# Ada weights by feature halves, the first qkv pairs in two halves

**Profiler page.** The page is one execution under the profiler, slowest core; times in us unless marked ns, Lnnn a source line. Parts: engine busy times, 40 slices in busy tenths (PEclk is TensorE's granted clock), DMA queues, the critical chain, the costliest instruction groups (busy, mean ns, idle before and its releaser), DMA issues.

```text
span 1381.5 us, 17282 instructions
## 1 busy us (share of the span) xinstructions
PE 1283.8 (93%) x6449; PEld 616.7 (45%) x6450; DVE 392.9 (28%) x987; ACT 185.0 (13%) x395; POOL 57.8 (4%) x52
## 2 busy tenths in 40 slices
PE   4999989999999999999899999999999998999996
PEld 1888868798853333332233332333333322333322
DVE  1698455642143112111121111211121111211112
ACT  2000203422021001000011000010011000010002
POOL 0210004320000000000000000000000000000000
PEclk8999999999998999999999999999999999999999
DMA  9998540007445999999999999699999999999994
GB/s 374 363 325 293 186 179 1 1 1 272 162 159 223 425 425 428 427 426 426 425 426 427 426 428 425 256 428 428 422 426 427 426 427 425 425 429 426 426 427 201
DMA packets 65525, 471.67 MB, mean 341 GB/s; under 512 B 3997, under 2 KB 4314, under 8 KB 31706
## 3 DMA queue, kind: packets, MB, share of 16 engines
q1 hardware_dynamic: 64672, 469.61, 82.5%
q10 hardware_dynamic: 538, 1.13, 0.3%
q0 software_dynamic: 288, 0.55, 0.2%
HBM read 470.23 MB, written 1.05 MB: 341 GB/s over the span
## 4 chain that ended last, share of the span: by engine, by line
PE 51%; DMA 42%; DVE 3%; SPq 2%; ACT 1%; issue 1%; POOL 0%; DVEq 0%
DMA ring<-in_exp_w_dram 41%; PE bank L1227 17%; PE bank L771 13%; PE bank L1253 6%; PE bank L1127 2%; DMA ring<-in_w_in_dram 2%; PE bank L1198 2%; SPq L477 2%; PE bank L1265 1%; PE bank L1219 1%; PE bank L934 1%; PE bank L1049 1%; PE bank L1033 1%; PE bank L1046 1%; PE bank L816 0%
## 5 line engine op out<-in xcount | busy, mean ns | idle before, releaser
L1227 PE MATMUL bank<-ring,work 128*64 128x512 f32 x2112 | 472.3, 598 | 48.9 <-DMA ring<-in_exp_w_dram 48.7
L1227 PEld LDWEIGHTS bank<-ring,work 128*64 128x64 f32 x2112 | 144.9, 137 | 373.4 <-issue 274.0
L1253 PE MATMUL bank<-ring,work 128*64 128x512 f32 x1056 | 233.9, 595 | 0.0
L771 PE MATMUL bank<-region_h,ring 128*128 128x256 f32 x704 | 156.4, 383 | 3.7 <-DMA ring<-in_w_in_dram 2.5
L771 PEld LDWEIGHTS bank<-region_h,ring 128*128 128x128 f32 x704 | 134.0, 192 | 22.7 <-DMA ring<-in_w_in_dram 2.9
L1253 PEld LDWEIGHTS bank<-ring,work 128*64 128x64 f32 x1056 | 72.8, 137 | 137.5 <-issue 137.5
L728 ACT ACTIVATE work<-work 128x256 f32<-128x256 f32 x66 | 27.5, 416 | 766.1 <-DVE work L1718 766.1
L1718 DVE TENSOR_SCALAR work<-bank 128x256 f32<-128x256 f32 x66 | 27.6, 419 | 347.6 <-PE bank L1227 347.6
L1745 DVE TENSOR_TENSOR work<-bank,work 128x512 f32<-128x512 f32 x33 | 22.8, 692 | 315.6 <-PE bank L1253 315.6
L1198 PE MATMUL bank<-qkv,work 128*64 128x512 f32 x272 | 65.9, 606 | 0.6 <-DVE work L1658 0.6
L1265 PE MATMUL bank<-work 64*128 64x512 f32 x264 | 65.6, 615 | 0.8 <-DVE work L1745 0.8
(11 more groups left out here) (298 smaller groups left out, 891.0 us busy)
## 6 DMA issues: line engine op xcount, KB each, us to landing
ring<-in_exp_w_dram SPq DMA_DIRECT2D x192, 2048.0 KB, 23.7
ring<-in_w_in_dram SPq DMA_DIRECT2D x13, 2048.0 KB, 13.1
ring<-in_ada_w_dram SPq DMA_DIRECT2D x12, 2048.0 KB, 13.7
ring<-in_w_gdn_out_dram SPq DMA_DIRECT2D x2, 2048.0 KB, 10.0
ring<-in_w_out_dram SPq DMA_DIRECT2D x2, 2048.0 KB, 15.3
ring<-in_w_pool_out_dram SPq DMA_DIRECT2D x1, 2048.0 KB, 8.0
region_x<-in_x_dram SPq DMA_DIRECT2D x2, 512.0 KB, 4.3
region_x<-in_x_dram ACTq DMA_DIRECT2D x2, 512.0 KB, 5.7
```

What stands on the lines that cost most here:

```text
L771: mm = nc.tensor.matmul(out_ap, w(k) if w else w_slot(n, j, k), rhs[:, k, :], start=(k == 0), stop=(k == kc - 1))
L1227: mm = nc.tensor.matmul(bank[b][h * SLOTS:(h + 1) * SLOTS, :], xT[:, c % 4, c // 4, :], slot_as(q, 2)[:, i, lo:lo + 512], start=False, sto ...
L1253: mm = nc.tensor.matmul(bank[2][o * SLOTS:(o + 1) * SLOTS, :], actT[:, b, c, h, :], slot_as(4 + b, 2)[:, h, lo:lo + 512], start=(b + h + c ...
```

**Timings so far.**

| what | before |
| --- | --- |
| device time, median of 3 | 1380.12 us (1379.35 to 1383.06) |
| the profiled execution, its time / its span | 1383.45 us / 1381.5 us |
| TensorE busy | 1283.8 us, 93% |
| VectorE busy | 392.9 us, 28% |
| chain that ended last | TensorE 51%, DMA 42% |
| qkv and other 128x256 products of line 771 | 156.4 us in 704 records |

**Task.**

```python
c_act = jax.nn.silu(c)
mod = (c_act @ ada_w[l] + ada_b[l])[:, None, :]
sh1, sc1, gt1, sh2, sc2, gt2 = jnp.split(mod, 6, axis=-1)
h = rmsnorm(x, norm_mix_g[l]) * (1.0 + sc1) + sh1
x = x + gt1 * hybrid_mixer(h, w_in[l], ...)      # h @ w_in: pool, q, k, v, z, gates
h = rmsnorm(x, norm_ffn_g[l]) * (1.0 + sc2) + sh2
x = x + gt2 * moe_ffn(h, ...)                    # top 4 of 32 experts
```

**Modification.** The four Ada chunks are now cut by columns: features 0 to 511 of `sh1` and of `sc1`, and then features 512 to 1023 of each. Each chunk is summed by itself in bank 5, copied, and turned into columns with a constant column `firsts`. The first two qkv chunks are loaded in two halves of four feature groups: the upper halves behind the first two Ada chunks, the lower ones behind all four. The first four qkv pairs are computed in two halves as well, each half waiting for its `hT`; x is turned in two halves; `hT` is written in two halves. From there on each `ada2` chunk stands ahead of its qkv chunk, the `ada2` column sums come one chunk of pairs later, and TensorE runs small products (`keep_warm`) whose result nobody reads.

```diff
@@ -65,7 +65,7 @@
 
 CONST = {}
 _at = 0
-for _name, _w in (("ident", P), ("ones", P), ("causal", P), ("near", P), ("cross", P), ("strict", P), ("before", P),
+for _name, _w in (("ident", P), ("ones", P), ("firsts", 1), ("causal", P), ("near", P), ("cross", P), ("strict", P), ("before", P),
                   ("octs", P), ("lane", OCT), ("off8T", P), ("off16T", P),
                   ("off32T", P), ("off64T", P), ("iota", S + 1), ("row", 1),
                   ("pick", 63), ("qscale", 1), ("count", len(WINDOWS) * 16), ("expert", E), ("sixteen", 2 * HEADS)):
@@ -86,6 +86,7 @@
 
     put("ident", r == q)
     put("ones", 1.0)
+    put("firsts", r[:, :1] % 32 == 0)
     put("causal", r <= q)
     put("near", near)
     put("cross", np.where(q < HALF, -1.0 * ((r > q) & (r < HALF)), 1.0 * near))
@@ -175,7 +176,7 @@
         conv_rows = work[:, 8960:9088]
         ba_strips = work[:, 8960:9216]
 
-        ada_row = qkv[:, 22:24, :].rearrange("p a s -> p (a s)")
+        ada_row = [qkv[:, i:i + 2, :].rearrange("p a s -> p (a s)") for i in (20, 22)]
         ada_sum = region_z[:, :, :].rearrange("p (b a h) s -> p b a (h s)", b=2, a=2)
 
 
@@ -255,7 +256,7 @@
             return bank[i][:, :].rearrange("p (a s) -> p a s", a=2)
 
         def turned(f):
-            return pair((1, 2, 3, 7)[f // 2])[:, f % 2, :]
+            return pair((1, 2, 6, 7)[f // 2])[:, f % 2, :]
 
         def quad(i):
             return bank[i][:, :].rearrange("p (h n) -> p h n", h=HG)
@@ -271,6 +272,7 @@
         fin_in = sem("fin_in")
         out_done = sem("out_done")
         landed = [sem(f"landed{i}") for i in range(RING)]
+        upper_in = [sem(f"upper_in{i}") for i in range(2)]
         used = [sem(f"used{i}") for i in range(RING)]
 
         vec_chain = sem("vec_chain")
@@ -412,18 +414,21 @@
         def slot_as(i, c):
             return ring[:, i, :, :].rearrange("p c n -> p (c n)").rearrange("p (c n) -> p c n", c=c)
 
-        chunks = [("ada", ada_w[0, 2 * P * q:2 * P * (q + 1), 0:2 * D].rearrange("(c p) n -> p c n", p=P))
-                  for q in range(4)]
-        for i in range(6):
-            chunks += [("qkv", cut(w_in, COL_QKV + CW * i)), ("ada2", cut(ada_w, CW * (4 + i)))]
-        chunks += [("ada2", cut(ada_w, CW * 10)), ("pool", cut(w_in, COL_POOL)), ("ada2", cut(ada_w, CW * 11))]
+        chunks = []
+        for half in range(2):
+            ada = [("ada", cut(ada_w, CW * (half + 2 * i))) for i in range(2)]
+            chunks += ada if half else ada + [("qkv", cut(w_in, COL_QKV + CW * i)) for i in range(2)]
+        for i in range(4):
+            chunks += [("ada2", cut(ada_w, CW * (4 + i))), ("qkv", cut(w_in, COL_QKV + CW * (2 + i)))]
+        chunks += [("ada2", cut(ada_w, CW * (8 + i))) for i in range(3)]
+        chunks += [("pool", cut(w_in, COL_POOL)), ("ada2", cut(ada_w, CW * 11))]
         chunks += [("gate0", cut(w_in, COL_GATE + CW * i)) for i in range(2)]
         chunks += [("pool_out", w_pool_out[0].rearrange("(c p) n -> p c n", p=P))]
         chunks += [("z", cut(w_in, COL_Z + CW * i)) for i in range(2)]
         chunks += [("gate1", cut(w_in, COL_GATE + D + CW * i)) for i in range(2)]
         chunks += [("gdn_out", cut(w_gdn_out, CW * i)) for i in range(2)]
         chunks += [("w_out", cut(w_out, CW * i)) for i in range(2)]
-        parts_of = {"ada": 2, "pool_out": 4}
+        parts_of = {"pool_out": 4}
         chunk_no = {}
         for n, (kind, _) in enumerate(chunks):
             chunk_no.setdefault(kind, []).append(n)
@@ -465,7 +470,7 @@
         @block.sync
         def _(sp):
             sp.dma_start(rows[ROW_C:ROW_C + 8, :], c.rearrange("b (r n) -> (b r) n", n=P)).then_inc(c_in, 16)
-            sp.dma_start(consts[:, 0:2 * P], const[:, 0:2 * P]).then_inc(const_in, 16)
+            sp.dma_start(consts[:, 0:2 * P + 1], const[:, 0:2 * P + 1]).then_inc(const_in, 16)
             for t in range(T):
                 sp.dma_start(xt[:, t, :], x[0, t * P:(t + 1) * P, :]).then_inc(x_in, 16)
             for n, (kind, src) in enumerate(chunks):
@@ -474,9 +479,15 @@
                 dst = ring[:, n % RING, :, :]
                 if kind in parts_of:
                     dst = slot_as(n % RING, parts_of[kind])
-                sp.dma_start(dst, src).then_inc(landed[n % RING], 16)
+                if n in chunk_no["qkv"][:2]:
+                    sp.dma_start(dst[:, 0:4, :], src[:, 0:4, :]).then_inc(upper_in[n - 2], 16)
+                else:
+                    sp.dma_start(dst, src).then_inc(landed[n % RING], 16)
                 if n == RING - 1:
-                    sp.dma_start(consts[:, 2 * P:CONST_W], const[:, 2 * P:CONST_W]).then_inc(tables_in, 16)
+                    for m in chunk_no["qkv"][:2]:
+                        sp.dma_start(ring[:, m, 4:8, :], chunks[m][1][:, 4:8, :]).then_inc(landed[m], 16)
+                if n == RING - 1:
+                    sp.dma_start(consts[:, 2 * P + 1:CONST_W], const[:, 2 * P + 1:CONST_W]).then_inc(tables_in, 16)
 
             def stream(e, blocks_before):
                 for s in range(RING):
@@ -569,8 +580,10 @@
             act.wait_ge(vec_eps, 1)
             nc.scalar.activation(stat[:, 0, 2:4], stat[:, 0, 0:2], ACT.Sqrt, scale=1.0 / D,
                                  bias=small[:, 16:17]).then_inc(act_xsq, 1)
-            act.wait_ge(used[3], 1)
-            nc.scalar.activation(ada_row, bank[5][:, :], ACT.Copy).then_inc(act_adarow, 1)
+            for i, n in enumerate(chunk_no["ada"]):
+                act.wait_ge(used[n], 1)
+                at_least(act, pe_adacol, i // 2)
+                nc.scalar.activation(ada_row[i % 2], bank[5][:, :], ACT.Copy).then_inc(act_adarow, 1)
 
             for i in range(12):
                 if i == 11:
@@ -763,50 +776,65 @@
                 if done_chunk:
                     mm.then_inc(used[done_chunk.pop() % RING], 1)
 
-            def project(out_ap, n, j, rhs, kc=KC, w=None, each=None):
+            def project(out_ap, n, j, rhs, kc=KC, w=None):
 
                 for k in range(kc):
-                    if each:
-                        pe.wait_ge(each, k + 1)
                     mm = nc.tensor.matmul(out_ap, w(k) if w else w_slot(n, j, k), rhs[:, k, :],
                                           start=(k == 0), stop=(k == kc - 1))
                     if k == 0:
                         carry(mm)
                 return mm
 
-            def ada_rows(q):
-
-                arrived(q)
-                w = slot_as(q % RING, 2)
-                for i in range(2):
-                    for j in range(4):
-                        mm = nc.tensor.matmul(bank[5][32 * j:32 * j + 32, :],
-                                              c_act[:, 2 * q + i:2 * q + i + 1].to_broadcast([P, 32]),
-                                              w[:, i, CW * j:CW * (j + 1)],
-                                              start=(q + i == 0), stop=(q == 3 and i == 1))
-                mm.then_inc(used[q % RING], 1)
+            def ada_rows(i):
+
+                n = chunk_no["ada"][i]
+                arrived(n)
+                at_least(pe, act_adarow, i)
+                for k in range(KC):
+                    j = k % 4
+                    mm = nc.tensor.matmul(bank[5][32 * j:32 * j + 32, :], c_act[:, k:k + 1].to_broadcast([P, 32]),
+                                          ring[:, n, k, :], start=(k < 4), stop=(k >= 4))
+                mm.then_inc(used[n], 1)
+
+            def ada_turned(i):
+
+                pe.wait_ge(act_adarow, i + 1)
+                if i == 2:
+                    pe.wait_ge(vec_hT, 1)
+                for f in range(4):
+                    mm = nc.tensor.matmul(bank[4][:, 4 * i + f:4 * i + f + 1], ada_row[i % 2][:, f * P:(f + 1) * P],
+                                          const_tile("firsts"), start=True, stop=True)
+                if i % 2:
+                    mm.then_inc(pe_adacol, 1)
 
             pe.wait_ge(const_in, 16)
             pe.wait_ge(c_in, 16)
             nc.tensor.transpose(bank[7][:, 0:8], rows[ROW_C:ROW_C + 8, :], ident[0:8, 0:8]).then_inc(pe_c, 1)
+            def keep_warm(times, b):
+
+                for _ in range(times):
+                    nc.tensor.matmul(bank[b][:, 0:P], ident, ident, start=True, stop=True)
+
+            def turn_x_half(half):
+
+                for f in range(4 * half, 4 * half + 4):
+                    for t in range(T):
+                        mm = nc.tensor.transpose(turned(f)[:, t * P:(t + 1) * P], xt[:, t, f * P:(f + 1) * P], ident)
+                mm.then_inc(pe_xT, 1)
+
+            keep_warm(16, 3)
             pe.wait_ge(act_c, 1)
             ada_rows(0)
             pe.wait_ge(vec_xn, 2)
-            for f in range(KC):
-                for t in range(T):
-                    mm = nc.tensor.transpose(turned(f)[:, t * P:(t + 1) * P], xt[:, t, f * P:(f + 1) * P], ident)
-            mm.then_inc(pe_xT, 1)
+            turn_x_half(0)
+            pe.wait_ge(rows_in, 16 * 9)
```

(81 more changed lines are left out.)

**Effect.** Change in run time: -0.36%.

The changed kernel takes 1376.87 us (median of 20 runs, 1372.94 to 1382.83), the kernel before, in runs beside it, 1381.41 us. The ratio is 0.9964, with a 95% interval from 0.9951 to 0.9978: 0.36% of 1381.41 us, or 5.0 us, faster (3.0 to 6.8 us by the interval). The forecast was a gain of 8.7 us.

What follows compares the result with a forecast made beforehand. Bound first by loads, then by TensorE. Third qkv chunk from 66.87 to about 57.4 us: 9.5 us, less the 0.79 us column sum, gives 8.7 us gain; forecast 1371.4 us, between 1366.5 and 1377.0.

Steps and rivals of the forecast that it cites:

- the shift: TensorE's chain from the third qkv chunk on, moved earlier by 8.7 us, should reach the kernel's end undiminished; loads idle later.
- and not TensorE, sets the gain: At the third qkv chunk: the wait for its load, landing at about 57.4 us, sets the gain, 66.87 - 57.4 = 9.5 us.
- the room that was claimed: VectorE has spare time: it waited 10.94 us before its copy at 172.29, and its convolutions start earlier too.

**Why the direction was right and the size was not.**

The prediction said that four half pairs (the products of the first four pairs of 128 columns over the first four of eight feature groups) could start on half of the Ada weights and fill the wait for the rest; that the other halves, here the second halves, would then run from about 40 to 54 us; that the third qkv chunk, landing at 57.4 us, would set the gain, 8.7 us; that the small products cost nothing; and that the shift would reach the end.

**Main cause of the measured outcome.** The gain comes from the first products starting at 24.23 us instead of 33.77, 9.54 us earlier. It is 5.25 us at the third qkv chunk because from 24.23 us on TensorE is busy almost without a gap: the work that before lay ahead of the first product, in waits for loads, now lies between the products. By the chain and the timeline it is 0.87 us of turning x, two Ada row products of 1.85 us and two sets of columns of 0.8 us, 6.2 us in all. The account closes, with the column sum of 0.79 us left out: from the first product to the third chunk's it was 33.77 to 66.08 us before, 32.31 us, which is 15.74 and 14.08 of products and a wait of 2.49. Now it is 24.23 to 60.83, 36.60 us: 28.5 of products, 6.2 of other work and 1.9 of waits. 9.54 + 32.31 - 36.60 = 5.25. With 3.57 us of further products put into this stretch the third chunk started 2.75 us later behind the first half pair, and the kernel's gain fell from 0.36% to 0.14%, in intervals that just overlap. With 2.63 us of this work taken out (GpSimd's small loads put later in both runs compared), the second halves began 2.64 us sooner behind the first half pair. With the half pairs put behind the Ada columns the third chunk started at 72.06 and the kernel was 0.51% slower than before.

**The step that failed** is the second halves from "about 40" to "about 54" us. They ran from 46.78 to 60.83. Their length was right (14.05 us), their start was not: 24.23 + 14.5 of half pairs + 6.2 of other TensorE work + 1.9 of waits among them = 46.8. The prediction gives no sum for its 40; without the 6.2 us the start would have been 40.6, so it most likely left that work out, which is inferred and not shown. With this step fell the sentence that the wait for the load, "and not TensorE, sets the gain". The landing itself was forecast at 57.4 and came at 57.4, but TensorE arrived 3.4 us after it, and these 3.4 us are what is missing from the gain of 8.7. That the landing would have set the start, had TensorE been sooner, no run shows. The hit to a tenth of a microsecond is partly luck: the four Ada chunks, 8.4 MB, came at 387 GB/s and not at 424 as before, by estimate 1.9 us that the forecast did not count, and what made up for them is open.

**The last Ada chunk** did land late, at 39.25 us, since two half chunks of qkv and the small loads of GpSimd, now triggered earlier, stood among the Ada chunks. On the chain of waits it looks like the cause: the DMA ends where TensorE begins. But with GpSimd's small loads put later it landed 3.1 us earlier, and only 0.8 us came back, the wait that TensorE had there. The load was critical by 0.75 us and TensorE's work was right behind it.

**The small products** showed no cost in the changed kernel, as forecast, but the prediction took them for mere filling. Without them the ratio was 0.9982 and not 0.9964, in intervals that overlap, and the third chunk started 2.7 us later, because the first half pair (5.38 us instead of 3.69) and the second halves (15.74 instead of 14.05) met a lower granted clock. So they may be worth up to half of the gain. The second of the two drops is not shown to be theirs: it came as well in a run that kept the small products and had less other work. Put into the kernel before by themselves they bring nothing (0.9998), as TensorE there waits for the second qkv chunk.

**The shift reached the end,** as forecast: 5.24 us at VectorE's copy at 167 us and 5.0 us in the ratio. VectorE had the room that was claimed; its wait ahead of that copy is 10.93 us, before it was 10.94.

**What to carry to other kernels.**

When work is pulled forward into a wait, list everything that the engine must still do between its new place and the next fixed point: what lay free in the same wait before is now in the way. That work is paid out of the earlier start (here 9.54 us earlier, 5.25 us gained). Where the chain of waits ends a load just as an engine begins, look at how long the engine really waited (here 0.75 us) before speeding up the load, and look whether the engine's clock is full when the pulled-forward work meets it.

**What the runs showed of the hardware.**

- The granted clock can hide what an edit gives. The second halves took 14.05 us at a clock of 1.00 in the changed kernel and 15.74 us in two other runs: with 2.6 us less TensorE work ahead of them (clock 0.50 from 45 to 47 us) and without small products (0.50 from 49 to 52 us). Just before them TensorE had stood idle for 1.12 to 1.13 us in all three, and what made the clock fall in two of them is not shown. The two levels show in the Ada row products of the changed kernel as well: the first took 1.92 us at 1.00, the second 3.52 us, with 0.50 from 18 to 21 us. The Trainium skill, "TensorE: Matmul & The Clock Gate", Part 1, tells of a clock gate that follows how busy TensorE has been, with 1.2 and 2.4 GHz as its levels; the two durations, 1.92 and 3.52 us, nearly two to one, agree with the two levels.
- Rows of 2 KB load more slowly than rows of 8 KB. The Ada chunks cut by rows came at 424 GB/s (10 to 20 us, before), cut by columns at 387, as the qkv chunks do. The Trainium skill, "DMA: Bandwidth & Descriptors", section Specifications, puts the minimum transfer for line rate at 512 B; here 2 KB pieces were still 9% below 8 KB pieces, and the measurement decides.
- Small loads cost more than their bytes. GpSimd's 0.55 MB would take 1.4 us at 387 GB/s, but the stretch in which they ran fell to 252 GB/s, and the Ada chunk behind them landed 3.1 us later than with them moved. "Issuing engines are not separate DMA queues", in the same page of the Trainium skill, says that loads of all issuing engines run on the same DMA engines and interleave; the run agrees.
- An Ada row product could not be thinned in proportion: all eight products, sixteen records, held TensorE for 1.85 us, a single one, two records, still for 0.97. In the changed kernel the sixteen records start in four groups of four, at 32.18, 32.63, 33.06 and 33.49 us, so records of different products run side by side there.
